# Residual operands of the joins made two tiles at a time, with four smaller moves beside it

**Profile.** One profiled execution on the slowest core, in us unless ns is written; L12 is line 12 of the kernel. 1 busy time (PEld: TensorE's weight loads), 2 busy tenths in 40 slices (PEclk: granted clock), 3 DMA queues, 4 the chain that ended last, 5 costly groups with the idle time before them and its releaser, 6 DMA issues.

```text
span 1691.2 us, 25458 instructions
## 1 busy us (share of the span) xinstructions
PE 1647.8 (97%) x10061; PEld 1414.5 (84%) x10061; DVE 1210.6 (72%) x1420; ACT 905.0 (54%) x1172; POOL 0.2 (0%) x4
## 2 busy tenths in 40 slices
PE   8999999999998999999999999999999999999998
PEld 7988888988987888899866778888888878899998
DVE  6768998876776887766677478777666676677754
ACT  5667664575447665477367453332233265666553
POOL 0000000000000000000000000000000000000000
PEclk9999999999999999999999999999999999999999
DMA  8626668745631566633130325446644532145552
GB/s 268 199 79 202 206 219 274 246 153 181 203 117 54 178 203 232 202 123 116 54 124 1 123 79 173 162 147 221 220 139 160 171 106 100 43 158 175 196 176 77
DMA packets 242968, 264.71 MB, mean 157 GB/s; under 512 B 7071, under 2 KB 223266, under 8 KB 242850
## 3 DMA queue, kind: packets, MB, share of 16 engines
q1 hardware_dynamic: 240924, 258.77, 46.7%
q10 hardware_dynamic: 1926, 4.32, 0.7%
HBM read 262.01 MB, written 1.05 MB: 156 GB/s over the span
## 4 chain that ended last, share of the span: by engine, by line
PE 78%; DVE 13%; ACT 7%; issue 2%; DMA 0%; DVEq 0%; ACTq 0%
PE ps L799 76%; DVE wlo L2153 4%; DVE y L2519 2%; ACT whi L1434 1%; ACT pr L2068 1%; PE ps L1326 1%; DVE y L2644 1%; DVE work L2193 1%; DVE y L2205 1%; DVE hid L2171 1%; DVE u L2627 0%; ACT u L1652 0%; DVE pr L2818 0%; DVE small L2810 0%; DVE u L2682 0%
## 5 line engine op out<-in xcount | busy, mean ns | idle before, releaser
L799 PE MATMUL ps<-u,whi 128*128 128x256 f32 (+1 forms) x3544 | 873.8, 334 | 11.7 <-DVE u L2682 5.4
L799 PEld LDWEIGHTS ps<-u,whi 128*128 128x128 f32 x3544 | 599.2, 190 | 97.4 <-issue 14.6
L799 PE MATMUL ps<-u,wlo 128*128 128x256 f32 (+1 forms) x2052 | 629.8, 307 | 0.0
L2153 DVE TENSOR_TENSOR wlo<-raw,whi 128x2048 fp32r<-128x2048 f32 (+6 forms) x213 | 454.1, 2132 | 173.5 <-ACT whi L1434 163.0
L1434 ACT ACTIVATE whi<-raw 128x2048 fp32r<-128x2048 f32 (+6 forms) x213 | 381.0, 1789 | 189.1 <-PE ps L799 165.2
L799 PEld LDWEIGHTS ps<-u,wlo 128*128 128x128 f32 x2052 | 389.2, 190 | 19.6
L799 PE MATMUL ps<-hid,whi 128*128 128x512 f32 (+1 forms) x1212 | 353.9, 364 | 1.2 <-DVE wlo L2153 1.0
L799 PE MATMUL ps<-hid,wlo 128*128 128x256 f32 (+1 forms) x864 | 261.5, 303 | 0.0
L799 PEld LDWEIGHTS ps<-hid,whi 128*128 128x128 f32 x1212 | 216.3, 189 | 41.9 <-issue 3.4
L799 PEld LDWEIGHTS ps<-hid,wlo 128*128 128x128 f32 x864 | 163.3, 189 | 7.0
L2519 DVE SCALAR_TENSOR_TENSOR y<-idle_half,cc,y 128x1024 f32<-128x1024 f32 x70 | 89.9, 1284 | 8.3 <-DVE wlo L2153 1.0
(11 more groups left out here) (287 smaller groups left out, 1638.7 us busy)
## 6 DMA issues: line engine op xcount, KB each, us to landing
raw<-in_ffn_w_up SPq DMA_DIRECT2D x44, 1024.0 KB, 5.0
raw<-in_w_ff_in SPq DMA_DIRECT2D x32, 1024.0 KB, 5.3
raw<-in_w_ff_out SPq DMA_DIRECT2D x32, 1024.0 KB, 5.5
modw<-in_w_mod SPq DMA_DIRECT2D x112, 256.0 KB, 4.1
idle_half<-in_w_mod SPq DMA_DIRECT2D x80, 256.0 KB, 4.6
raw<-in_w_in_dil SPq DMA_DIRECT2D x18, 1024.0 KB, 5.1
raw<-in_w_in_sb SPq DMA_DIRECT2D x11, 1024.0 KB, 6.5
raw<-in_w_ple_gate SPq DMA_DIRECT2D x8, 1024.0 KB, 5.2
```

The lines of the kernel that those rows point to most:

```text
L799: return pe.matmul(out_, lhsT, rhs, start=start, stop=stop, skip_group_check=True)
L2153: nc.vector.tensor_tensor(wlo[:, s % SPLIT, 0:n], raw[:, c["r"] % RAW, 0:n], whi[:, s % SPLIT, 0:n].bitcast(F32), ALU.subtract).then_inc(* ...
```

**Old kernel.**

- time, median of 3 runs: 1692.61 us (1691.82 to 1807.14)
- profiled execution: 1693.03 us, its span 1691.2 us
- granted TensorE clock: 0.997
- TensorE (PE) busy: 1647.8 us, 97%
- weight load (PEld) busy: 1414.5 us, 84%
- VectorE (DVE) busy: 1210.6 us, 72%
- ScalarE (ACT) busy: 905.0 us, 54%
- chain that ended last: PE 78%, DVE 13%, ACT 7%, issue 2%
- TensorE waiting for the joins' low halves (`residual_low`): 5.4 us, 8 times, longest 1.6 us

**Computes.**

```python
def rms_norm(x, g):
    x32 = x.astype(jnp.float32)
    y = x32 * lax.rsqrt(jnp.mean(x32 * x32, axis=-1, keepdims=True) + EPS)
    return (y * g.astype(jnp.float32)).astype(x.dtype)

# first_block, per layer i
        h = h + rms_norm(y, g_mix_post[i])
        u = rms_norm(h, g_ffn_pre[i])
        f = jnp.square(jax.nn.relu(u @ w_ff_in[i])) @ w_ff_out[i]
        h = h + rms_norm(f, g_ffn_post[i])
        gate = jax.nn.sigmoid(rms_norm(h, g_ple[i]) @ w_ple_gate[i])
        h = h + (p[i] @ w_ple[i]) * gate

# second_block
def modulate(x, shift, scale):
    return rms_norm_2(x) * (1.0 + scale) + shift

        ml = (jax.nn.silu(c) @ w_mod[i] + b_mod[i]).reshape(B, N_MOD, 1, D)
        xl = xl + ml[:, 2] * ol
        xl = xl + ml[:, 5] * conv_ffn(modulate(xl, ml[:, 3], ml[:, 4]),
                                      ffn_w_up[i], ffn_conv_w[i], ffn_conv_b[i], ffn_w_down[i])
```

**Modification.** Five edits. In the joins the second and third pair of tiles go another way: ScalarE writes gain times `h` into `y` tile by tile, then copies both tiles to `uh` in one instruction, and VectorE subtracts both from `y` in one. In the modulated phases with 512 columns the first tile is no longer treated apart. Behind the first layer's gate, the first two low halves are made ahead of the last gate group's multiplication. A last group with two chunks is read out ahead of the weight split and the modulation step of its first chunk. And two chunks lose their modulation step, so that later steps move back in the table.

```diff
-            if job["name"] == "ff_in0" and ck["g"] == 0 or job["name"] == "stick_v" and r > 1 or ...
+            if job["name"] == "ff_in0" and ck["g"] in (0, 15) or job["name"] == "dil_qk2" and ck["g"] == 3 or job["name"] == "stick_v" and r > 1 or ...
                 room = 0
...
         def scaled_first(p, k):
 
-            return "mod" in p and (k == 0 or p["T"] == S and k % 2 == 0)
+            return "mod" in p and p["T"] == S and k % 2 == 0
...
+            def residual_pair(p, g):
+
+                for k in (2 * g, 2 * g + 1):
+                    act.wait_ge(*own())
+                    nc.scalar.activation(y[:, k, 0:S], h[:, k, 0:S], ACT.Copy, scale=gain(p, k, "pre")).then_inc(*up("scalar_step"))
+                act.wait_ge(*own())
+                nc.scalar.activation(uh[:, 2 * g:2 * g + 2, 0:S], y[:, 2 * g:2 * g + 2, 0:S], ACT.Copy).then_inc(*up("operand_high", (p["i"], 2 * g + 1)))
...
                     for g in range(4):
                         act.wait_ge(*at("tiles_ready", (i, g)))
-                        residual_high(p, 2 * g)
-                        residual_high(p, 2 * g + 1)
+                        if g in (1, 2):
+                            residual_pair(p, g)
+                        else:
+                            residual_high(p, 2 * g)
+                            residual_high(p, 2 * g + 1)
...
+            def residual_low(p, k):
+
+                dve.wait_ge(*at("operand_high", (p["i"], k)))
+                dve.wait_ge(*own())
+                nc.vector.scalar_tensor_tensor(ul[:, k, 0:S], h[:, k, 0:S], gain(p, k, "pre"), uh[:, k, 0:S].bitcast(F32), ALU.mult, ALU.subtract).then_inc(
+                    *up("operand_low", (p["i"], k)))
...
                     dve.wait_ge(*at("weights_used", grp[-1]["s"]))
+                    if g == 3 and phases[i + 1]["kind"] == "scale":
+                        residual_low(phases[i + 1], 0)
+                        residual_low(phases[i + 1], 1)
                     dve.wait_ge(*own())
                     nc.vector.tensor_tensor(ge[:, g % 2, :, :], A_, root_wide(2), ALU.mult).then_inc(*up("group_read_v", key))
...
+                    def pair_low(g):
+                        dve.wait_ge(*at("operand_high", (i, 2 * g + 1)))
+                        dve.wait_ge(*own())
+                        nc.vector.tensor_tensor(ul[:, 2 * g:2 * g + 2, 0:S], y[:, 2 * g:2 * g + 2, 0:S], uh[:, 2 * g:2 * g + 2, 0:S].bitcast(F32), ALU.subtract).then_inc(
+                            *up("operand_low", (i, 2 * g)))
+                        C.note("operand_low", (i, 2 * g + 1))
...
                         for g in range(1, 4):
                             scaled(g)
-                            residual_low(2 * g - 2)
-                            residual_low(2 * g - 1)
+                            if g == 1:
+                                residual_low(p, 0)
+                                residual_low(p, 1)
+                            else:
+                                pair_low(g - 1)
                             added(g)
...
+                        short_tail = tail(p, grp[0]["g"]) and len(grp) == 2
                         for c in grp[:-1]:
+                            if short_tail:
+                                continue
                             split_low(c["s"] + SPLIT)
                             mod_keep(c["r"] - 3)
                             mod_scaled(c["r"])
...
                         evac(p, grp)
+                        if short_tail:
+                            split_low(grp[0]["s"] + SPLIT)
+                            mod_keep(grp[0]["r"] - 3)
```

More of the change, by code:

```diff
@@ L406, in build @@
                 room = 0
-            if job["name"] == "ff_in0" and ck["g"] == 0 or job["name"] == "stick_v" and r > 1 or job["name"] == "ff_in1" and not 3 < ck["g"] < 7 or job["name"] == "stick_qk" and ck["g"] < 2:
+            if job["name"] == "ff_in0" and ck["g"] in (0, 15) or job["name"] == "dil_qk2" and ck["g"] == 3 or job["name"] == "stick_v" and r > 1 or job["name"] == "ff_in1" and not 3 < ck["g"] < 7 or job["name"] == "stick_qk" and ck["g"] < 2:
                 room = 0
@@ L2677, in added @@
                             *up("tiles_ready", (i, g)))
-                    def residual_low(k):
-                        dve.wait_ge(*at("operand_high", (i, k)))
+                    def pair_low(g):
+                        dve.wait_ge(*at("operand_high", (i, 2 * g + 1)))
                         dve.wait_ge(*own())
-                        nc.vector.scalar_tensor_tensor(ul[:, k, 0:S], h[:, k, 0:S], gain(p, k, "pre"), uh[:, k, 0:S].bitcast(F32), ALU.mult, ALU.subtract).then_inc(
-                            *up("operand_low", (i, k)))
+                        nc.vector.tensor_tensor(ul[:, 2 * g:2 * g + 2, 0:S], y[:, 2 * g:2 * g + 2, 0:S], uh[:, 2 * g:2 * g + 2, 0:S].bitcast(F32), ALU.subtract).then_inc(
+                            *up("operand_low", (i, 2 * g)))
+                        C.note("operand_low", (i, 2 * g + 1))
                     if kind == "join":
@@ L2690, in _ @@
                             scaled(g)
-                            residual_low(2 * g - 2)
-                            residual_low(2 * g - 1)
+                            if g == 1:
[3 more added lines that the diff above has]
+                                pair_low(g - 1)
                             added(g)
-                        residual_low(6)
-                        residual_low(7)
-                    else:
-                        for k in range(4):
-                            residual_low(k)
+                        residual_low(p, 6)
+                        residual_low(p, 7)
+                    else:
+                        for k in (2, 3):
+                            residual_low(p, k)
                         gated_embedding(phases[i - 1], 3)
                         for k in range(4, 8):
-                            residual_low(k)
+                            residual_low(p, k)
                 elif kind == "linear":
```

**Effect.** New time over old: 1.0028, so close to no change.

| | before | after |
|---|---|---|
| median | 1692.01 us | 1697.15 us |
| range | 1691.39 to 1807.14 us | 1695.47 to 1697.79 us |
| profiled execution, its span | 1693.03, 1691.2 us | 1695.96, 1694.0 us |

Slower by 5.1 us: the ratio is 1.0028, with a 95% interval of 1.002 to 1.0036. The median of 1692.01 has more runs of the kernel before behind it than the 1692.61 above; one of them, at 1807.14 us, was a disturbed run and is left out of the ratio.

A forecast was written before the change was run, and what follows sets the result against it. TensorE is busy 97% of the span, so the change can act only at the seams, where matmuls wait for split operands. Terms: 1692.6 + 6 (joins) - 1.6 - 1 = 1696; predicted 1695.5 us, range 1690.5 to 1699.5.

The forecast's parts named there:

- 3.15 for that period: First join, from sum to sum: about 3.15 us instead of 2.63, 0.5 more for each pair.
- the added copy counts fully: Joins before the gate: ScalarE's added copy comes three instructions before the first matmul; 2 us on each join, together 4.
- two copies of 1.29: Joins before the gate: ScalarE also carries two copies of 1.29 us, and TensorE already waits 0.61 for the third pair.
- 1 us for each join behind a mixer: Joins of the first kind: 0.5 us more for each pair, about 1.0 for a join, 2 for the two.
- modulated phases of 512 columns: Two phases where TensorE starts on the first tile's low half: plain route makes it 0.8 us earlier in each, minus 1.6.
- two low halves moved ahead of the gate's multiplication: First layer's gate: making these low halves early was put at 0 us.
- The allowance of 1 us for the moved steps and the last group: Two moved modulation steps and the last group's order: minus 1 us together, with no profile row behind it.
- The rival outcome: Joins: pairs absorbed where TensorE still has sums, modulation steps leave a crowded stretch; 1690 us, no chance of its own given.

**Why the prediction was right, and where its terms were off.**

The forecast was 1695.5 us with a range of 1690.5 to 1699.5: slower by some 3 us, far within 2%. The kernel before took 1692.01 us, the changed one 1697.15. Direction and range held; the change was 5.1 us where 2.9 were forecast, 2.2 us too small.

**The main cause: the paired route in the joins.** With it alone in the kernel before the time was 1699.39 us, against 1692.46 on the same chip; with it alone taken out of the changed kernel it was 1689.64. In a join VectorE and ScalarE hand each pair of residual tiles to and fro, and TensorE waits for the low half. Before, the first low half could start as soon as ScalarE had made the first high half (0.52 us); now it waits for two scalings and one copy (1.05 and 0.63 us), and the next pair's sum (VectorE's addition of the branch to the residual) waits behind it. In the first join the time from one sum to the next went from 2.63 to 3.20 us, and TensorE's wait for the second pair from 0.91 to 2.06. The prediction had worked out 3.15 for that period from the instruction times of the kernel before; this step was right. The loss alone and the gain alone add up to 4.1 us (6.9 - 2.8), where the whole change cost 5.1; the intervals of the three ratios are wide enough for that, and no run says where the 1.0 us would lie.

**It is the order more than the work.** A ScalarE copy of the same size added to the kernel before, behind both high halves, where no low half waits for it, cost nothing in the joins behind the mixers and 0.8 us in each join ahead of a gate, where ScalarE also moves the embedding out of PSUM; the time was 1693.38 against 1692.46 us. For the gate's joins the prediction said that the added copy counts fully, and put 2 us on each. The traces show 1.98 and 2.00, but not by that reason alone: the two copies of 0.63 us cost 0.8 where nothing waits for them, and the other 1.2 is the order. The 2 was not added up from rows, so that its agreement is in part luck. (The prediction's "two copies of 1.29" are, in the row, two copies that take 1.29 us together, twice in each such join.)

**The term that was mis-sized: 1 us for each join behind a mixer.** The traces show 2.17 and 1.53. Two things were missed. First, the forecast took each of the two pairs to add the 0.5 us by which the period grew, and left out that the first low half also comes later within its own period. With the paired route alone in the kernel, the second pair's matmuls start 1.16 us later behind the root that opens the first join, not 0.5, and the third pair's 1.66:

```profile
151.44 0.50 PE L799 MATMUL ps<-u,whi 128*128 128x512 f32 x1 [2.06 <-DVE u L2699]
...
154.64 0.50 PE L799 MATMUL ps<-u,whi 128*128 128x512 f32 x1 [0.66 <-DVE u L2699]
```

(The root starts at 144.41 there; in the kernel before it starts at 144.44 and these matmuls at 150.31 and 153.01.) What follows them in the join is TensorE's own work, in both kernels, so that nearly the whole delay stays. It comes to 1.53 to 1.55 us in each such join, in every trace in which the clock did not fall. Second, which the forecast did not have at all, behind the longer wait the granted clock can fall to its lower level: in the changed kernel's first join it was 1.00 through the wait of 2.06 us and 0.54 over the 3.7 us behind it, and that join lost 0.6 us more than the third one, which had the same wait and stayed at 1.00. The joins came to 7.7 us where 6 were forecast.

**What was given back.** With the paired route taken out, the other four edits gain 2.8 us (1689.64 against 1692.46); 2.6 were forecast, but the parts are others, and the agreement of the sums is luck. The modulated phases of 512 columns were put at 0.8 each, and in the first TensorE started 0.58 us earlier behind the root: the wait for the first tile fell from 0.95 to 0.38. In the second it fell from 0.96 to 0.38 in the changed kernel, but only to 0.61 with the paired route taken out. The step left out was ScalarE: on the plain route it makes two scalings and a wide copy of the first tile (1.24 and 0.63 us) where it made two high halves in 0.95, and VectorE now stands 0.22 us for that copy. The last group of two chunks, read out ahead of the weight split, has a gain of its own. In the first layer's last down projection of the kernel before, VectorE was in a split when the first tile was done, and made both tiles in one go from 1360.35:

```profile
1357.47 2.29 DVE L2153 TENSOR_TENSOR wlo<-raw,whi 128x2048 fp32r<-128x2048 f32 x1
...
1360.35 2.11 DVE L2226 SCALAR_TENSOR_TENSOR h<-ps,modc,h 128x256 f32<-128x256 f32 x4
...
1362.11 2.18 PE L799 MATMUL ps<-sq,squares 128*128 128x512 f32 x4 [0.68 <-ACT sq L1535]
```

In the changed kernel VectorE has made the first tile and waits 2.15 us for TensorE's last product before it makes the second, and the 0.68 us wait of TensorE ahead of the sums is gone:

```profile
1361.56 1.00 DVE L2247 SCALAR_TENSOR_TENSOR h<-ps,modc,h 128x256 f32<-128x256 f32 x2
...
1364.71 1.00 DVE L2247 SCALAR_TENSOR_TENSOR h<-ps,modc,h 128x256 f32<-128x256 f32 x2 [2.15 <-PE ps L799]
...
1365.37 2.19 PE L799 MATMUL ps<-sq,squares 128*128 128x512 f32 x4
```

That is some 0.8 us of the 1.39 by which the stretch around it is shorter in the three traces with the edit and in none without. The two low halves moved ahead of the gate's multiplication cost 0.2 us, not 0, by the stretch that holds them in the three traces with the edit: the first matmul of the projection comes sooner (the wait was 1.62 and is 1.31), but the multiplication that the gate's chain needs comes later. For the moved modulation steps no sure number can be given. The stretch from the first to the second join was shorter by 0.36 to 0.87 us in the three traces with them and between -0.10 and +0.37 in the two without; the one from the third to the fourth gave -1.20, -1.51 and +0.51 with the same table of steps, which is chance of single executions. Of the 2.8 us some 1.3 are thus not placed: 0.8 for the last group and about 1 for the two modulated phases, less 0.2 for the gate, make 1.5 or 1.6. The allowance of 1 us for the moved steps and the last group had no row behind it, and the moved steps' share of it stays open.

**The rival outcome**, that the joins' delay would be absorbed in TensorE's sums and the time end at 1690, was wrong because the sums stand behind the pairs in TensorE's order: the delay moves them instead of being hidden by them.

**What to carry to other kernels.**

Where two engines hand small pieces to and fro and a third waits for them, fewer and wider instructions help only if the first piece does not come later; draw the period from one sum to the next and the time to the first piece before counting instructions. Here VectorE had 12 instructions and 3.3 us less to do (ScalarE had 6.5 us more), and the kernel lost 5.1 us. A bundle of edits is better timed in parts: four of the five gained 2.8 us, and the one that gave the change its name lost 7.

**What the runs showed of the hardware that was not expected.**

A wait of about 2 us was followed by a fall of TensorE's clock to its lower level, but not each time. In the traces with the pairs there are four such waits of 2.04 to 2.06 us (two in the changed kernel, two in the kernel with the pairs alone). Behind one of each two the granted clock fell, once at the first matmul after the wait, once 0.8 us later; each time it was back within 4 us. It cost 0.64 and 0.68 us, less than half of the slow stretch, in part because the wait of 0.66 us ahead of the third pair was there anyway and was gone. In the one trace with the first 1.9 us of the wait filled by matmuls that nothing reads, neither fell; two waits are too few to say that the filler did it. The Trainium skill (TensorE: Matmul & The Clock Gate, section What's actually happening) says that a gate passes all or half of a 2.4 GHz clock by how busy TensorE has been recently; the traces show the levels 1.00 and 0.50 and the falls told here behind waits, and leave open why only some waits are followed by one.

Such falls go with the scatter between single executions. Of 27 executions of the kernel before, the nine with a mean granted clock of 0.997 took 1692.95 to 1694.57 us, and the 18 with 0.998 or 0.999 took 1691.67 to 1692.76. In the profiled one of the kernel before the fall came in the latent attention, behind a wait of 1.42 us, in a stretch with several of them:

```profile
888.00:892.00 4.00, 2.44 (x11) 1.20 (x9) 3.27 (x8) 2.86 (x8) 0.00 (x0) 0.88 0.00 0
892.00:896.00 4.00, 4.00 (x18) 2.79 (x16) 3.27 (x8) 2.36 (x6) 0.00 (x0) 0.50 0.02 4
896.00:900.00 4.00, 4.00 (x23) 2.60 (x23) 2.00 (x6) 1.69 (x6) 0.00 (x0) 0.76 0.01 2
```

Over these 12 us the mean is 0.72. In the same phase it is 1.00 in the changed kernel and in the one with the paired route alone, the two whose clock fell in a join, and 0.86 in the three others (paired route taken out, copy behind the high halves, wait filled). Yet all five are 1.3 to 1.5 us shorter than the kernel before in the stretch of 222.6 us that holds it, those at 0.86 (1.32, 1.51 and 1.42) as much as those at 1.00 (1.50 and 1.31): the shorter fall cost nothing that these traces show, and only the longer one goes with a loss. Single traces of two kernels that differ by a few us should therefore be compared stretch by stretch with the clock beside each, and not by their ends.

In ScalarE a plain copy took 0.63 us at 128x512 and 0.42 at 128x256, so the second tile of a pair costs 0.21 us there, and half of the small copy is a part that does not grow with it; a 128x256 copy that also multiplies by the gain took 0.51. In VectorE the plain subtraction took 0.69 for two tiles and 0.43 for one, and the low half that multiplies and subtracts in one instruction 0.48. The pair saved ScalarE nothing all the same, because the wide copy came as a third instruction (1.05 and 0.63 us against 1.05) and not in place of two.
